# Bias vectors computed early, and a re-ordered seam between the first FFN and the mixer, in a decoder trunk on eight cores

### What is the reference?

```python
def half_ffn(x, pre_g, post_g, w_gate, w_up, w_down):
    h = rmsnorm(x, pre_g)
    u = jax.nn.silu(h @ w_gate) * (h @ w_up)          # 1024 -> 2816
    return x + 0.5 * rmsnorm(u @ w_down, post_g)

def layer(x, ...):
    x = half_ffn(x, ffn1...)
    h = rmsnorm(x, mix_pre_g)
    qa, ka, va, logf, qb, kb, vb, ga, gb = in_projection(h, w_in, b_f)
    o_a = forgetting_attention(qa, ka, va, logf)      # 8 heads
    parts = [dilated_window(qb[g], kb[g], vb[g],      # 3 groups of 4 heads
                            group_bias(rel_bias, g, window, dil)) for g in range(3)]
    o_b = combine_groups(parts)
    x = x + rmsnorm((ga * (o_a @ w_proj_a) + gb * (o_b @ w_proj_b)) @ w_out, mix_post_g)
    return half_ffn(x, ffn2...)

def group_bias(rel_bias, g, window, dil):             # rel_bias: 32 buckets x 12 heads
    buckets = t5_buckets(np.arange(window // dil + 1) * dil)
    return rel_bias[buckets][:, heads_of_group(g)].T
```

### What does the change do?

- The tables for the bias pieces are loaded at the start, into columns of h that are free then. The pieces are multiplied between the first gate and up products, copied by ScalarE, and stored once each to a small DRAM vector (bias_vec). GpSimd issues the 128-fold writes to bias_rows from there, one at the first gate step of each of pairs 2 to 7, and the copies of the window buffers at pairs 8 to 10.
- The pre-norm of the quarters (norm) is spread among the first gate and up products; the gather of past forget values moves to pair 1.
- The down products of the last two pairs add up in the same PSUM bank, and VectorE adds the sum to acc once instead of twice.
- In the mixer's split, ScalarE makes the high part from acc directly with the gain as its scale, and VectorE the low part in one operation for all tiles (GpSimd had three of eight tiles). The post-norm's gain and factor are one operation on VectorE's five tiles.
- On TensorE's queue alone, the first parts of the keys and two value products come before the row sums and rows ("ahead").

```diff
     last = FFN_ITERS - 1
-    for half in range(2):
-        s += [("gate1", 0, half), ("up1", 0, half), ("pre_sum", 2 * half), ("pre_sum", 2 * half + 1)]
-        s += [("gate_scale", 0, half), ("up_scale", 0, half)] + ([("norm", 0), ("norm", 1)] if half else [])
-        s += [("gate1", 1, half), ("up1", 1, half), ("gate_scale", 1, half), ("up_scale", 1, half)]
-    s += [("norm", 2), ("norm", 3), ("t_sum", 1), ("t_sum", 3), ("t_sum", 2), ("t_split", 1), ("b_split", 1)]
+    s += [("gate1", 0, 0), ("up1", 0, 0), ("pre_sum", 0), ("pre_sum", 1), ("gate_scale", 0, 0), ("up_scale", 0, 0)]
+    s += [("bias", n) for n in range(len(BIAS_PIECES) + 1)]
+    s += [("gate1", 1, 0), ("norm", 0), ("up1", 1, 0), ("norm", 1), ("gate_scale", 1, 0), ("up_scale", 1, 0)]
+    s += [("pre_sum", 2), ("pre_sum", 3), ("gate1", 0, 1), ("norm", 2), ("up1", 0, 1), ("norm", 3)]
+    s += [("gate_scale", 0, 1), ("up_scale", 0, 1), ("t_sum", 1), ("gate1", 1, 1), ("t_sum", 3), ("t_sum", 2), ("t_split", 1)]
+    s += [("up1", 1, 1), ("b_split", 1), ("gate_scale", 1, 1), ("up_scale", 1, 1)]
     down = lambda i, half: [("down1", i, m, half) for m in range(KD)]
     both = lambda i: [("down1", i, m, half) for m in range(KD) for half in range(2)]
     first = both(0)
@@ -155,18 +156,20 @@
     for i in range(1, FFN_ITERS):
         s += win("gate", i) + (both(i - 1) if 1 < i < last else []) + win("up", i)
-    s += down(last - 1, 0) + down(last, 0)
-    first, second = down(last - 1, 1), down(last, 1)
-    s += first[:2] + [("post_sum", 0)] + first[2:4] + [("post_sum", 1), ("post_row", 0)] + first[4:6]
-    s += [("post_row", 1), ("mix_high", 0)] + first[6:] + second[:4]
-    s += [("mix_high", 1), ("mix_square", 0)] + second[4:] + [("mix_square", 1)]
-    s += [("bias", n) for n in range(len(BIAS_PIECES) + 1)]
-    s += [("mix_sum", 0), ("mix_sum", 1), ("mix_row", 0), ("mix_row", 1)]
+    ahead = lambda step: [("ahead", step)]
     ka = lambda p: [("key", "a", p, 0, part) for part in range(2)]
     va = lambda n: [("value", "a", n, t) for t in range(KD)]
-    s += [ka(0)[0], ("post_sum", 2), ("post_sum", 3), ka(1)[0], ("post_row", 2), ka(2)[0], ("post_row", 3), ("mix_high", 2),
-          ka(3)[0]] + va(0)[:1] + [("mix_high", 3)] + va(0)[1:2] + [("mix_square", 2)] + va(0)[2:4]
-    s += [("mix_square", 3), ("forget", 0), ("mix_sum", 2), ("mix_sum", 3), ("mix_row", 2), ("mix_row", 3), ("forget", 1)]
+    one, two = down(last - 1, 0), down(last, 0)
+    s += one[:4] + two[:4] + one[4:] + two[4:]
+    one, two = down(last - 1, 1), down(last, 1)
+    s += one[:2] + [("post_sum", 0)] + one[2:4] + [("post_sum", 1), ("post_row", 0)] + two[:1] + [("post_row", 1)] + two[1:2]
+    s += [("mix_high", 0)] + two[2:4] + [("mix_high", 1)] + one[4:] + two[4:5] + [("mix_square", 0)] + two[5:6]
+    s += [("mix_square", 1)] + two[6:]
+    s += ahead(ka(0)[0]) + [("post_sum", 2), ("post_sum", 3)] + ahead(ka(1)[0]) + [("post_row", 2), ("post_row", 3)]
+    s += [("mix_sum", 0), ("mix_sum", 1)] + ahead(ka(2)[0]) + [("mix_row", 0), ("mix_row", 1)] + ahead(ka(3)[0])
+    s += [ka(0)[0], ("mix_high", 2)] + ahead(va(0)[0]) + [ka(1)[0], ("mix_high", 3)] + ahead(va(0)[1]) + [ka(2)[0], ka(3)[0]]
+    s += va(0)[:3] + [("mix_square", 2)] + va(0)[3:4] + [("mix_square", 3), ("forget", 0)] + va(1)[:4]
+    s += [("mix_sum", 2), ("mix_sum", 3), ("mix_row", 2), ("mix_row", 3), ("forget", 1)]
     kb = lambda pair: [("key", "b", pair, g, part) for g in range(3) for part in range(len(K_PARTS[g]))]
     qa = lambda p: [("query", p)]
...
-EMPTIED_BY = dict(bias="dve", pre_sum="act", post_sum="act", post_row="act", mix_sum="act", mix_row="act",
...
+        elif step[0] == "down1":
+            bank = step[2]
+            seam = True
+        elif step[0] in ("post_sum", "post_row", "mix_sum", "mix_row"):
+            bank = 6 + sums % 2
+            sums += 1
+            seam = step != ("mix_row", 3)
         else:
-            bank = turn % (2 if narrow else 8)
+            bank = turn % (2 if narrow else 6 if seam else 8)
             turn += 1
...
             stationary = weights(step, width, off)
             out = None
             for n in range(tiles):
                 (hi, lo), (r_hi, r_lo) = stationary(n), rhs(n)
                 out = bank_of(step, r_hi.shape[-1])
-                pe.matmul(out, hi, r_hi, start=(n == 0), stop=False)
-                pe.matmul(out, hi, r_lo, start=False, stop=False)
-                last = pe.matmul(out, lo, r_hi, start=False, stop=(n == tiles - 1))
+                pe.matmul(out, hi, r_hi, start=(first and n == 0), stop=False, skip_group_check=not (first and end))
+                pe.matmul(out, hi, r_lo, start=False, stop=False, skip_group_check=not (first and end))
+                last = pe.matmul(out, lo, r_hi, start=False, stop=(end and n == tiles - 1),
+                                 skip_group_check=not (first and end))
             last.then_inc(mm_done, 1)
...
-        def new_x(eng, step, tiles, normed_, done):
+        def dve_new_x(dve, step):
             q = step[1]
-            n = tiles.stop - tiles.start
-            eng.wait_ge(emptied["act"], PRODUCTS[step].empty)
-            eng.wait_ge(post_scaled, KD * (q // 2 + 1))
+            tiles = slice(0, DVE_TILES)
+            dve.wait_ge(emptied["act"], PRODUCTS[step].empty)
+            dve.wait_ge(post_sq, KD * (q // 2 + 1))
+            for k in range(DVE_TILES):
+                last = dve.scalar_tensor_tensor(out=acc[:, k, quarter(q)], in0=acc[:, k, quarter(q)], scalar=gains[:, 1, k:k + 1],
+                                                in1=rinv[:, q % 2, :], op0=ALU.mult, op1=ALU.mult)
+            last.then_inc(post_normed, 1)
+            dve.wait_ge(post_normed, q + 1)
+            dve.wait_ge(x_in[q], 32)
             part = acc[:, tiles, quarter(q)]
-            eng.tensor_tensor(part, part, rinv[:, q % 2:q % 2 + 1, :].broadcast_to([P, n, QUART]), ALU.mult
-                              ).then_inc(normed_, 1)
-            eng.wait_ge(normed_, q + 1)
-            eng.wait_ge(x_in[q], 32)
-            eng.tensor_tensor(part, part, xs[q][:, tiles, :], ALU.add).then_inc(done, 1)
+            dve.tensor_tensor(part, part, xs[q][:, tiles, :], ALU.add).then_inc(x_new, 1)
+
+        def pool_new_x(pool, step):
+
+            q = step[1]
+            tiles = slice(DVE_TILES, KD)
+            pool.wait_ge(emptied["act"], PRODUCTS[step].empty)
+            pool.wait_ge(post_scaled, (KD - DVE_TILES) * (q // 2 + 1))
+            part = acc[:, tiles, quarter(q)]
+            pool.tensor_tensor(part, part, rinv[:, q % 2:q % 2 + 1, :].broadcast_to([P, KD - DVE_TILES, QUART]), ALU.mult
+                               ).then_inc(post_normed_pool, 1)
+            pool.wait_ge(post_normed_pool, q + 1)
+            pool.wait_ge(x_in[q], 32)
+            pool.tensor_tensor(part, part, xs[q][:, tiles, :], ALU.add).then_inc(x_new_pool, 1)
         def act_mix_high(act, q):
-            act.wait_ge(x_new, q + 1)
-            act.wait_ge(x_new_pool, q + 1)
-
+            if q == 1:
+                act.wait_ge(h_hi_done, 6)
+                act.activation(h[:, :, 0, NEW], h[:, :, 0, 0:NB].bitcast(F32), ACT.Copy)
+            for part, ready in enumerate((x_new, x_new_pool)):
+                act.wait_ge(ready, q + 1)
+                for k in (range(0, DVE_TILES), range(DVE_TILES, KD))[part]:
+                    last = act.activation(h[:, k, 0, quarter(q)], acc[:, k, quarter(q)], ACT.Copy, scale=gains[:, 2, k:k + 1])
+                last.then_inc(h_hi_done, 1)
             if q == 0:
                 act.dma_start(x_keep[:, :, OWN:NO], acc[:, :, 0:NB]).then_inc(x_kept[0], 16)
             if q == 3:
                 act.dma_start(x_keep[:, :, 0:OWN], acc[:, :, Q0:NT]).then_inc(x_kept[1], 16)
-            for k in range(KD):
-                last = act.activation(xs[q][:, k, :], acc[:, k, quarter(q)], ACT.Copy, scale=gains[:, 2, k:k + 1])
-            last.then_inc(mix_scaled, 1)
-            act.wait_ge(mix_scaled, q + 1)
-            if q == 0:
-                act.activation(h[:, :, 0, NEW], xs[q][:, :, 0:NB], ACT.Copy)
-            act.activation(h[:, :, 0, quarter(q)], xs[q][:, :, :], ACT.Copy).then_inc(h_hi_done, 1)
-
-        def mix_low(eng, q, tiles, done):
-            eng.wait_ge(h_hi_done, 4 + q + 1)
-            for at, to in ([(slice(0, NB), NEW)] if q == 0 else []) + [(slice(0, QUART), quarter(q))]:
-                last = eng.tensor_tensor(h[:, tiles, 1, to], xs[q][:, tiles, at], h[:, tiles, 0, to].bitcast(F32), ALU.subtract)
-            last.then_inc(done, 1)
+        def dve_mix_low(dve, q):
+            if q == 1:
+                dve.wait_ge(h_ready, 5)
+                dve.tensor_copy(h[:, :, 1, NEW], h[:, :, 1, 0:NB].bitcast(F32))
+            for part in range(2):
+                dve.wait_ge(h_hi_done, 4 + 2 * q + part + 1)
+                for k in (range(0, DVE_TILES), range(DVE_TILES, KD))[part]:
```

(140 more changed lines are left out.)

67 lines of the change are left out of this document (31 added, 36 removed).

### Where does the old version spend its time?

How to read it: one execution, slowest core, us unless ns; L and a number is a source line. 1 busy time by engine, 2 the same in 40 slices (tenths; PEclk the granted TensorE clock), 3 DMA queues, 4 the chain that set the end, 5 groups by cost and what they waited for, 6 DMA issues and landing times. The chain is left out here.

```text
span 1609.9 us, 17517 instructions; the slowest of 8 cores (1590.5 to 1609.9 us)
## 1 busy us (share of the span) xinstructions
PE 1261.3 (78%) x6550; PEld 1065.7 (66%) x6550; DVE 814.7 (51%) x1252; ACT 552.6 (34%) x1004; POOL 338.1 (21%) x310
## 2 busy tenths in 40 slices
PE   3857999999997899999610008278999979887997
PEld 2736877877876687777400007266889868677997
DVE  6683546556553555546720004245454357366884
ACT  3534312312312122234510001434333344356774
POOL 2421322322212122131420000520000233130110
PEclk9978999999999899999855558678999978667999
DMA  5300201201114111106122223322121365354883
GB/s 170 97 14 26 79 27 53 73 33 53 66 40 104 40 53 36 69 27 222 40 41 23 21 24 58 43 75 74 40 74 60 114 190 166 143 173 137 286 270 105
DMA packets 45391, 138.42 MB, mean 86 GB/s; under 512 B 10075, under 2 KB 13837, under 8 KB 44211
## 3 DMA queue, kind: packets, MB, share of 16 engines
q1 hardware_dynamic: 31280, 110.12, 20.9%
q0 software_dynamic: 8608, 15.86, 5.6%
q10 hardware_dynamic: 5420, 11.31, 2.5%
HBM read 130.17 MB, written 9.75 MB: 87 GB/s over the span
## 5 line engine op out<-in xcount | busy, mean ns | idle before, releaser
L717 DVE TENSOR_TENSOR w_lo<-w_raw,w_hi 128x1024 fp32r<-128x1024 f32 (+2 forms) x245 | 261.8, 1082 | 122.4 <-ACT w_hi L709 120.0
L709 ACT ACTIVATE w_hi<-w_raw 128x1024 fp32r<-128x1024 f32 (+2 forms) x245 | 211.8, 883 | 117.2 <-PE ps L792 69.4
L790 PE MATMUL ps<-h,w_hi 128*128 128x512 f32 (+3 forms) x480 | 195.4, 407 | 71.7 <-DVE w_lo L717 48.6
L791 PE MATMUL ps<-h,w_hi 128*128 128x512 f32 (+3 forms) x480 | 191.4, 399 | 0.0
L792 PE MATMUL ps<-h,w_lo 128*128 128x512 f32 (+3 forms) x480 | 191.1, 398 | 0.0
L790 PEld LDWEIGHTS ps<-h,w_hi 128*128 128x128 f32 x480 | 95.0, 198 | 97.3 <-DVE w_lo L717 52.7
L717 DVE TENSOR_TENSOR w_lo<-factor_sums,w_hi 128x512 fp32r<-128x512 f32 x80 | 55.3, 691 | 167.0 <-ACT w_hi L709 166.7
L821 PE MATMUL ps<-block,w_hi 128*128 128x512 f32 x320 | 127.1, 397 | 9.6 <-DVE product_sums L943 9.5
L2245 DVE TENSOR_TENSOR acc<-acc,ps 128x512 f32<-128x512 f32 x160 | 105.1, 684 | 46.7 <-PE ps L792 46.7
L823 PE MATMUL ps<-block,w_lo 128*128 128x512 f32 x320 | 126.5, 395 | 0.0
L822 PE MATMUL ps<-block,w_hi 128*128 128x512 f32 x320 | 126.1, 394 | 0.0
(11 more groups left out here) (367 smaller groups left out, 2846.6 us busy)
## 6 DMA issues: line engine op xcount, KB each, us to landing
w_raw<-w_chunks SPq DMA_DIRECT2D x201, 512.0 KB, 4.5
x_again<-x_t ACTq DMA_DIRECT2D x4, 1024.0 KB, 17.6
x_quarter<-x_t ACTq DMA_DIRECT2D x3, 1024.0 KB, 15.8
bias_rows<-bias_row POOLq DMA_DIRECT2D x3, 1024.0 KB, 44.9
w_raw<-w_chunks SPq DMA_DIRECT2D x8, 384.0 KB, 4.6
bias<-bias_rows POOLq DMA_DIRECT2D x8, 256.0 KB, 5.2
cache_rows<-cache_b ACTq DMA_DIRECT2D x4, 384.0 KB, 4.0
bias<-bias_rows POOLq DMA_DIRECT2D x8, 160.0 KB, 4.8
```

The source lines that it names most:

```text
L709: last = act.activation(dst(hi_of), src, ACT.Copy)
L717: last = dve.tensor_tensor(dst(lo_of), src, dst(hi_of).bitcast(F32), ALU.subtract)
L790: pe.matmul(out, hi, r_hi, start=(n == 0), stop=False)
L791: pe.matmul(out, hi, r_lo, start=False, stop=False)
```

### How long did it take before?

| | before |
|---|---|
| median of 3 runs | 1612.65 us |
| profiled execution | 1611.71 us |
| its span, slowest core (7) | 1609.9 us |
| spans of the cores | 1590.5 to 1609.9 us |
| mean granted clock of the cores | 0.868 to 0.88 |
| PE busy | 1261.3 us (78%) |
| DVE busy | 814.7 us (51%) |
| ACT busy | 552.6 us (34%) |
| POOL busy | 338.1 us (21%) |
| DMA bias_rows<-bias_row, 1024 KB, to landing | 44.9 us |

### What was expected?

The prediction took the order of two queues, VectorE's and GpSimd's, as the bound, not TensorE or bandwidth. Its sum: 1612.65 - 177 (idle stretches) - 10 (seam) - 5 (norms) + 5 (splits, loads, writes) = about 1425 us, range 1403 to 1448.

### What happened to the run time?

New time over old: 0.9023, so faster.

The kernel after took 1454.22 us (median of 4 runs, 1447.52 to 1466.8), the kernel before 1612.88 us on the same chip: a ratio of 0.9023, 95% interval 0.8953 to 0.9093. Forecast were 1425 us with a range of 1403 to 1448 us. The direction was right; the gain was 158.7 us where about 188 were forecast, and the time lies above the range. In some executions of any of these kernels the cores of a die show a lower clock and take some per cent longer; all ratios here leave those out.

The account below looks back on a forecast made before the run.

Parts of the forecast that it names:

- The main cause: Seam: TensorE's two idle stretches, 151.8 and 25.6 us, tied to late 128-fold bias writes, both go: 177 us gained.
- The chain: Seam: VectorE's bias copies wait four times for writes, 149.7 us; diagonals queue behind them, so TensorE idles 151.8 us.
- The seam's rework: Seam, 760 to 820 us: shared banks remove 16 additions to acc and keys issued ahead fill gaps: 10 us gained.
- the change puts the products at the start, where they cost little: Start: bias products moved there cost little; no term of their own in the sum.
- The spread norms: Start, 80 to 130 us: spreading the norms among first products gives perhaps 5 us.
- The writes beside the weight loads: FFN: about 5 us lost, together with splits and loads formerly made during the long idle time.
- The strongest way to the other side: FFN: GpSimd held 44 us at each of four issues, gate products stop TensorE; 176 us back, about 1612 us.

### Why was the prediction right in direction and too low in time?

**The main cause was seen.** The gain is the end of two idle stretches of TensorE, 151.8 and 25.6 us, that hung on six late 128-fold writes of the bias. With the bias made early, the start re-ordered and the whole seam left as before, the kernel took 0.9034 of the time of before (1455.42 to 1463.4 beside 1616.45 us), and the full change 0.9023 (1454.22 beside 1612.88 us). The forecast counted 177 us for the two; the wait for the diagonals of the row factors fell to 11.6 us, and that behind GpSimd to nothing.

**The chain was told rightly, but its size has two causes that the forecast did not name.** The forecast said that VectorE's copies wait for the writes and that the row factors, which TensorE needs, stand behind the copies. Each of VectorE's waits lasted as long as a write, and a write from 4 partitions of SBUF took 44.9 us where the same 1 MB from a DRAM vector took 14.1 us. With the source alone changed, place and order kept, TensorE's wait fell from 151.8 to 53.8 us and the kernel took 0.9203 of the time of before (1499.96 and 1504.17 beside 1630.09 and 1634.37 us). So about 70% of the 177 us (98 + 25.6 = 124 us) came from the source; of the 54 us that were left, 11.6 us remain in the kernel after, whose writes have another place. The change of source alone is thus worth all but some 29 us of the whole gain, as the early products and writes cost time of their own (below). The order was the reason that the waits were on TensorE's path; the source was the reason that they were long.

The other cause is that the six writes ran one by one. The forecast has GpSimd held only at its last issue. In the kernel before it was held at every issue but the first, though the second piece had been copied by 818 us. The second to fifth issues came 0.2 to 0.5 us after the start of the copy that the landing of the write before had set free (the first three issues):

```profile
816.86 1.14 DVE L2189 COPY bias_row<-ps 12x384 f32<-12x384 f32 x2
818.80 1.16 POOL L1838 DMA_DIRECT2D bias_rows<-bias_row  x1
853.69 0.41 DVE L2189 COPY bias_row<-ps 12x256 f32<-12x256 f32 x1 [35.69 <-DMA bias_rows<-bias_row]
854.16 1.12 POOL L1838 DMA_DIRECT2D bias_rows<-bias_row  x1 [34.21 <-DVE bias_row L2189]
899.34 0.68 DVE L2189 COPY bias_row<-ps 12x512 f32<-12x512 f32 x1 [45.24 <-DMA bias_rows<-bias_row]
899.56 1.08 POOL L1838 DMA_DIRECT2D bias_rows<-bias_row  x1 [44.28 <-issue]
```

So two buffers did not put two writes under way at a time. More buffers were not tried, but would at best have moved the wait: with VectorE waiting for no write at all and the six writes from DRAM issued in a row at the seam, GpSimd was still held for 62.8 us and TensorE waited 50.1 us.

**The seam's rework was sized about right.** 10 us were forecast for shared banks and keys ahead. From the last block product of the FFN to the end the slowest core took 688.4 us after the change and 701.4 us with the old seam and the early bias: 13 us, or 8 us by the medians of the cores. Together with the stalls, the part from the FFN's end on became 872.9 - 688.4 = 184.5 us shorter on the slowest cores (180 us by the medians), against 187 forecast.

**The step that failed: "the change puts the products at the start, where they cost little".** They cost about 21 us there: with the pre-norm back in its old order and the pieces early, the FFN's first block product came at 151.6 us (median of the cores) instead of 130.4 us. Only two PSUM banks serve the pieces, so TensorE's third product waits until ScalarE has copied the first, and ScalarE reaches that copy only after its share of the first gate and up: 14.5 us, and then products and copies go one by one. From the first of the 12 small matmuls to the last 20.6 us pass (41.1 to 61.7 us on core 6), in which each takes 0.4 to 1.1 us. Put ahead of that share, the wait was 5.6 us and the FFN's first block product came at 135 to 137 instead of 142 to 145 us; put one tile later, the wait was 13.1 us and the start 139 to 142 us. The forecast gave these products no term in its sum and no reason for that; where their copies stand in ScalarE's queue was not looked at.

**The spread norms were sized too low, on the right side.** 5 us were forecast and 8 measured: with the norms back together the first block product came at 148 to 153 us instead of 142 to 145 us. The start as a whole was forecast 5 us shorter and is 13 us longer, a miss of 18 us.

**The writes beside the weight loads were mis-sized.** 5 us were set for them and for all that the idle time had hidden. With the six writes taken out of the FFN, its first to last block product took 595.2 us (median of the cores) instead of 620.4 us: they cost 25 us. After each of the first five writes ScalarE waits 3.4 to 6.2 us on core 6 for a weight chunk that comes late; here after the first and second (issued at 198 and 266 us). Without the writes in the FFN no core shows such a wait at these places:

```profile
209.67 1.15 ACT L738 ACTIVATE w_hi<-w_raw 128x512 fp32r<-128x512 f32 x2 [3.62 <-DMA w_raw<-w_chunks]
279.96 1.15 ACT L738 ACTIVATE w_hi<-w_raw 128x512 fp32r<-128x512 f32 x2 [6.25 <-DMA w_raw<-w_chunks]
```

The FFN grew by only 15 us, from 604.9 to 620.4 us. The likely reason is that the copies of the window buffers, issued in one go before, are spread over three pairs now. Before, they went out at 495.2 us, and the next weight chunk came 18 us late:

```profile
521.28 1.15 ACT L709 ACTIVATE w_hi<-w_raw 128x512 fp32r<-128x512 f32 x2 [18.08 <-DMA w_raw<-w_chunks]
```

TensorE then waited 16.6 us for a weight split, and in the FFN with the copies spread and without the writes, which took 9.7 us less than before, the longest such wait is 6.2 us. No run spreads these copies alone. So the miss here is about 10 us, and with the 18 us of the start it makes nearly all of the 29 us between 1425 and 1454 us. The split is rough, as the FFN took 606 to 625 us on the cores of one execution.

**The strongest way to the other side did not come.** It was that GpSimd is held at its issues inside the FFN, as it was at the seam. No issue was held there: the writes are some 68 us apart and land in 24.4 us at most. Issued in a row at the seam from the DRAM vector, they did hold GpSimd for 62.8 us and TensorE for 50.1 us, and that kernel took 0.9162 of the time of before (1478.71 to 1481.57 us).

### What carries over to other kernels?

When a small product moves to "where TensorE has room", look at who empties its bank, what stands ahead of that copy in the other engine's queue, and how many banks the chain has; if there are two, the third product waits for that queue. A long write behind a wait has two prices, its length and its place: test a change of its source first, as one extra small write for each piece took 124 us off the seam here while all else stayed in order. If an engine is held at its issues, count what stands behind them in its queue, and look whether two such writes get under way at all before you add buffers. Traffic that is spread under a stage fed by weight loads is not free: multiply the delay of one load by the number of transfers (some 4 us for each of six here).

### What did the runs show of the hardware?

- The same 128-fold write of 1 MB, issued by GpSimd in the idle time of the seam, took 44.9 us from 12 partitions' rows in SBUF (4 of them for each write) and 14.1 us from a DRAM vector. In both the 16 DMA engines were busy by the same share, 0.24, while they moved 24 and 81 GB/s by the profile. The first stretch is of the kernel before, the second of the kernel with the source changed:

```profile
855.00:899.00 44.00, 0.00 (x0) 0.00 (x0) 0.00 (x0) 0.00 (x0) 0.28 (x1) 0.50 0.24 24
```

```profile
849.00:862.00 13.00, 0.00 (x0) 0.00 (x0) 0.00 (x0) 0.00 (x0) 1.60 (x2) 0.50 0.24 81
```

- A share of 0.24 is what 4 of 16 engines give if they are busy all the time, in both; it is a mean and does not show which they are. The Trainium skill, page "DMA: Bandwidth & Descriptors", section "Why a DMA increments its semaphore by 16 and not by 1", says that a DMA is split over the largest number of engines up to 16 that divides the slowest dimension of both its sides, with 16 as an exception for some direct copies issued by GpSimd. That dimension is here the 4 heads of a group, and the share of 0.24 agrees with 4. Why the same write is slower when it reads from SBUF is not shown by a run. A write with the 128 rows as its slowest dimension was not tried.
- Beside the weight loads the write from DRAM took 18.7 us (core 0) to 23.3 us (core 6) instead of 14.3 us, and the FFN of the cores spread from 606 to 625 us, where without the writes it was 594 to 601 us.
- GpSimd went on past its first issue without a hold and was then held at each of the five others: 62.8 us in all for the six writes from DRAM in a row, and 34.2, 44.3, 24.0, 43.9 and 44.1 us for those from SBUF, each until the write before it had landed. The profile puts the 34.2 us down to VectorE's copy, but the copy of that piece had been made 35 us before. A small write was taken at once behind a write of 768 KB (issued at 837.37 behind 836.20 us, in the kernel with the source changed), and GpSimd then waited 11 us for it to land. What limits the large ones, their bytes or their number of rows, was not measured.
